# Late layers: the first weight piece of a stage starts its products with the input's high part, one wait per part

## The chip, the cores and the metric

The kernel runs on one core of one Trainium2 chip. The metric is device time in microseconds (us) of one execution, from which the median of several runs is taken. One execution has also been recorded by the hardware profiler; all rows below are from it. The engines are called PE (TensorE; PEld is its queue of weight loads), ACT (ScalarE), DVE (VectorE), POOL (GpSimd) and SP (SyncE, which here only issues transfers).

## The reference, cut to what matters

256 tokens of width 1024 go through a first block (state-space and attention mixers, then a mixture of 32 experts) and a second block of four layers. The change is in the second block:

```python
def second_block(x, ...):
    for i in range(4):
        g = norm_g[i]
        hn = _rms(x, g[0])
        m = mixer(hn)              # i = 0, 3: conv; 1: pool; 2: differential attention
        x = x + _rms(m, g[1])
        f = _swiglu(_rms(x, g[2]), ffn_w_gate[i], ffn_w_up[i], ffn_w_down[i])
        x = x + _rms(f, g[3])
```

A conv mixer begins with `hn @ w_in`, the attention mixer with `hn @ w_qkv`, and each feed-forward part with `hn @ ffn_w_gate`. All of it is float32 to within a tolerance.

## The kernel before, in words

**Stages.** The four layers run one after the other. Each has a mixer and a feed-forward part (FFN). A stage begins when the residual stream `x_t` (tokens on partitions) has been updated by DVE; PE turns it by 16 transposes (line 945), so that channels lie on partitions, in 8 chunks of 128 channels by 256 tokens, in PSUM. Seven of the eight stages then take this turned input straight into matrix products: the mixers of layers 0, 2 and 3, and the FFN of all four layers. The pool mixer of layer 1 works otherwise.

**High and low parts.** Float32 accuracy is got from reduced-precision (fp32r) matmuls by splitting both operands into a high part and a low remainder. For the input, ACT copies a chunk of PSUM, scaled by the norm's gain, into `h2[0]` (the high part, tile `x_parts`; shown on line 1506) and signals `late_h_high`; DVE then takes scaled chunk minus high part into `h2[1]` (the low part, here in `arena_parts`; shown on line 1683) and signals `late_h_low`. ACT's chunk c waits for DVE's chunk c-2, so the two engines walk through the 8 chunks nearly in step.

**Weights.** A piece is 128 x 2048 numbers (1 MB): 16 blocks of 128 x 128, two output halves m by eight chunks k. SP loads pieces into a ring of 6 slots, each transfer waiting until PE has read the piece six before (`late`). ACT makes the high part of each piece (line 1446, `ring_parts`), DVE the low part (line 427), and DVE signals `late_low`, for which PE waits in `late_weights`. Four pieces are split ahead.

**The products.** `product` (lines 522 to 526) issues three matmuls for a block: weights high by input high (line 524), weights high by input low (line 525), weights low by input high (line 526). A piece is 8 chunks x 2 halves x 3 = 48 matmuls of 256 columns. For the first piece of a stage, PE waits ahead of each chunk k for `late_h_low` to have counted chunk k; the high part is then there too. In a mixer this stands in `late_pair`, in an FFN in `hidden_pair` with `first`.

**After the first piece.** The norm's factor per token (one over the root mean square) isn't in the input but multiplied in later. ACT computes it after its 8 chunks (squares, line 1482; Ln, line 1487; Exp, line 1488), DVE makes two diagonal tiles of it (`lnv`, line 1680) and signals `diagonal_ready`, and PE spreads them over the partitions by two products with ones (`spread_rstd`, line 953), which stand in PE's order right behind the first piece. From then on PE goes through the stage's remaining pieces: 11 more in a conv mixer and then 4 of its output product, 32 more in an FFN.

The order on every engine is the one in which the code is written.

Of the kernel before, what the change touches and what calls it, by code (L numbers as in the profile page):

```python
# [19 lines left out]
KC = D // P  # L20
# [174 lines left out]
MIXER_H, FFN_H = (0, 0, 3, 5), (1, 2, 4, 6)  # L195
# [53 lines left out]
def build(nc, io):  # L249
    with ExitStack() as ctx:  # L250
        sems = {}

        def sem(name):
            if name not in sems:
                sems[name] = ctx.enter_context(nc.semaphore(name))
            return sems[name]
# [41 lines left out]
        def shaped(v, dims):  # L298
            if len(dims) == 2:
                return v.rearrange("p (a b) -> p a b", b=dims[1])  # L300
            if len(dims) == 3:
                return v.rearrange("p (a b c) -> p a b c", b=dims[1], c=dims[2])
            return v

        def view(at, *dims):
            return shaped(arena[:, at:at + int(np.prod(dims))], dims)

        def parts(at, *dims):

            return shaped(arena_parts[:, at:at + int(np.prod(dims))], dims)  # L310

        def pa(name, *dims):
            at, w = PAR.at[name]
            return shaped(par[:, at:at + w], dims)

        def co(name):
            at, w = CON.at[name]
            return con[:, at:at + w]
# [55 lines left out]
        cnt, extra, start, end_, exc = (view(16664 + n * E, E) for n in range(5))  # L374
# [15 lines left out]
        h2 = (shaped(x_parts[:], (KC, T)), parts(4096, KC, T))  # L390
# [23 lines left out]
        def halves(b, n=1):  # L414

            return psum[:, b:b + n, :].rearrange("p a (m t) -> p (a m) t", t=T)
# [14 lines left out]
        def wide(half):  # L431
            return slice(HALF * half, HALF * half + HALF)

        def tok(t):
            return slice(P * t, P * t + P)
# [78 lines left out]
        def _(pe):  # L514
            mm = nc.tensor.matmul
# [3 lines left out]
            def blocks_of(slot):  # L519
                return ring[:, slot, :].rearrange("p (b c) -> p b c", c=P)  # L520

            def product(out, w, a, start, stop, **more):

                mm(out, w[0], a[0], start=start, stop=False, **more)  # L524
                mm(out, w[0], a[1], start=False, stop=False, **more)  # L525
                return mm(out, w[1], a[0], start=False, stop=stop, **more)  # L526

            def slot_parts(n):

                return ring_parts[:, RAW + n % RAW, :], ring_parts[:, n % RAW, :]  # L530
# [11 lines left out]
            def next_slot():  # L542
# [10 lines left out]
               start=True, stop=True)  # L553
# [92 lines left out]
            for half in range(2):  # L646
                slot = next_slot()
                for k in range(4 * half, 4 * half + 4):
                    for t in range(TT):
                        last = mm(psum[:, t, :], h[:, k, t * P:(t + 1) * P], ring[:, slot, (k % 4) * 512:(k % 4 + 1) * 512],  # L650
                                  start=k == 0, stop=k == KC - 1)
# [101 lines left out]
            for k4 in range(2):  # L753
                pe.wait_ge(sem("merged"), 3 + k4)
                for m in range(2):
                    for k in range(4 * k4, 4 * k4 + 4):
                        last = mm(halves(0)[:, m, :], blocks_of(slot)[:, m * KC + k, :], h[:, k, :],
                                  start=k == 0 and m == 0, stop=k == KC - 1, skip_group_check=True)
# [15 lines left out]
            for k in range(KC):  # L774
                pe.wait_ge(sem("h_ready"), KC + k + 1)
                j = k % 4
                last = mm(psum[32 * j:32 * j + 32, 2, 0:T], pa("router_w", KC, E)[:, k, :], h[:, k, :],
                          start=k < 4, stop=k >= 4, skip_group_check=True, tile_position=(0, 32 * j))
            last.then_inc(sem("router_done"), 1)

            def turn_h(t, k):
                return turn(psum[:, 4 + 2 * t + k // 4, (k % 4) * P:(k % 4 + 1) * P], h[:, k, t * P:(t + 1) * P], ident)
# [5 lines left out]
            for t in range(TT):  # L788
                last = mm(psum[:, 2, T + t * E:T + (t + 1) * E], strips[:, t * P:(t + 1) * P], co("one_hot"),
                          start=True, stop=True)  # L790
# [3 lines left out]
            for k in range(KC):  # L794
                last = turn_h(1, k)
# [12 lines left out]
            for i, src in enumerate((posm, wts)):  # L808
                for t in range(TT):
                    last = turn(psum[0:E, 2, (2 * i + t) * P:(2 * i + t + 1) * P], src[:, t, :], ident)  # L810
# [95 lines left out]
            for t in range(TT):  # L906
                for half in range(2):
                    last = mm(psum[:, 2 * t + half, :], posw[0:E, T + t * P:T + (t + 1) * P], b_down[0:E, wide(half)],
                              start=True, stop=False, skip_group_check=True)
# [47 lines left out]
            def late_weights(n, more=0):  # L957

                pe.wait_ge(late_low, more + (n + 1))
                return two_blocks(n)  # L960
# [6 lines left out]
            def bank_of_pair(reader):  # L967

                n = len(pair_readers)
                if n >= 2:  # L970
                    pe.wait_ge(*pair_readers[n - 2])
                pair_readers.append((sem(reader), 1 + sum(r[0] is sem(reader) for r in pair_readers)))
                return n % 2

            def two(pair_, *at_):
                return tuple(p[(slice(None),) + at_] for p in pair_)

            def late_pair(src, reader, ready=None):

                bank = bank_of_pair(reader)  # L980
                w = late_weights(at["late"])
                for k in range(KC):
                    if ready is not None:
                        pe.wait_ge(ready[0], ready[1] + k + 1)
                    for m in range(2):
                        last = product(halves(bank)[:, m, :], two(w, m * KC + k), two(src, k),
                                       start=k == 0 and m == 0, stop=k == KC - 1, skip_group_check=True)
                last.then_inc(late, 1)
                at["late"] += 1
# [138 lines left out]
            def ffn(layer):  # L1128
                n0 = at["late"]
                it = layer * FC2  # L1130

                def hidden_pair(n, i, buf, more=0, first=False):

                    for half in range(2):
                        w = late_weights(n + half, more)
                        for k in range(KC):
                            if first and half == 0:
                                pe.wait_ge(sem("late_h_low"), FFN_H[layer] * KC + k + 1)
                            for m in range(2):
                                last = product(halves(4 + 2 * half + buf)[:, m, :], two(w, m * KC + k), two(h2, k),  # L1140
                                               start=k == 0 and m == 0, stop=k == KC - 1, skip_group_check=True)
                        last.then_inc(late, 1)
                        if first and half == 0:
                            spread_rstd(3)

                def back(n, i, buf, more=0, begin=False, end=False):

                    pe.wait_ge(sem("f_low"), i)
                    late_weights(n, more)
                    w = slot_parts(n)  # L1150
                    order = [(t, half, k) for k in range(2) for t, half in REGIONS]
                    if end:
                        order = [(t, half, k) for t, half in REGIONS for k in range(2)]
                    for t, half, k in order:
                        last = product(psum[:, 2 * t + half, :], two(f_parts, buf, k, tok(t)),
                                       two(w, slice(k * D + half * HALF, k * D + (half + 1) * HALF)),
                                       start=begin and k == 0, stop=end and k == 1, skip_group_check=True)
                        if end and k and (t, half) != REGIONS[-1]:
                            last.then_inc(sem("out_done"), 1)
                    last.then_inc(late, 1)  # L1160

                hidden_pair(n0, it + 1, 0, first=True)
                hidden_pair(n0 + 2, it + 2, 1)
                back(n0 + 4, it + 1, 0, begin=True)
                n = n0 + FFN_HEAD
                with pe.Fori(0, FFN_TRIPS) as i:
                    hidden_pair(n, i * 2 + (it + 3), 0, i * FFN_BODY)
                    back(n + 2, i * 2 + (it + 2), 1, i * FFN_BODY)
                    hidden_pair(n + 3, i * 2 + (it + 4), 1, i * FFN_BODY)
                    back(n + 5, i * 2 + (it + 3), 0, i * FFN_BODY)  # L1170
                n = n0 + FFN_PIECES - FFN_TAIL
                hidden_pair(n, it + FC2, 0)
                back(n + 2, it + FC2 - 1, 1)
                back(n + 3, it + FC2, 0, end=True)
                at["late"] = n0 + FFN_PIECES

            for layer in range(LAYERS):
                ready = (sem("late_h_low"), MIXER_H[layer] * KC)
# [15 lines left out]
            for i, (t, half) in enumerate(REGIONS):  # L1194
                pe.wait_ge(sem("xt_ready"), 4 * (RESULTS - 1) + i + 1)
                for c in range(4):
                    last = turn(psum[:, 4 + 2 * t + half, tok(c)], x_t[:, t, (4 * half + c) * P:(4 * half + c + 1) * P], ident)
# [1232 lines left out]
```

## Time and profile before

| | us |
|---|---|
| median of 3 runs | 2422.86 |
| the three runs | 2422.68, 2422.86, 2426.01 |
| the profiled execution | 2423.9 |
| its span, first to last instruction | 2422.1 |
| mean granted clock of PE, share of full | 0.986 |
| PE busy in the span | 2315.6 (96%) |
| DVE busy, ACT busy | 1048.4 (43%), 691.4 (29%) |

The span is what the trace explains; about 1.8 us of the profiled execution's own time lie around it. The second block's layers take the span from about 1300 us to its end. The granted clock is given as a share of full speed: 1 is the level of 2.4 GHz, 0.5 that of 1.2 GHz.

### The profile page before, as it was taken

Reading aid. Unit: us, or ns where it says so; the run is one execution under the profiler, and the core shown is the slowest. Engines: PE = TensorE matmul, PEld = TensorE weight load, DVE = VectorE, ACT = ScalarE, POOL = GpSimd, SP = SyncE. Lnnn points to the kernel's source line nnn. Section 1 sums busy time; section 2 is a strip of 40 time slices with the busy share of each in tenths; the row PEclk is TensorE's granted clock in tenths of the full one; section 3 lists DMA queues with packets and bytes.
Section 4 is the critical chain, followed back from the end, with each engine's and each line's share of the span. In section 5 each row is a group of like instructions: output and inputs, shape, how many; then the busy total and the mean of one; then the engine's idle time right before and its main releaser. Section 6 shows DMA issues by size and latency. Waiting matters only on the chain.

```text
span 2422.1 us, 34200 instructions
## 1 busy us (share of the span) xinstructions
PE 2315.6 (96%) x13529; PEld 1558.5 (64%) x13530; DVE 1048.4 (43%) x1491; ACT 691.4 (29%) x945; POOL 4.9 (0%) x6
## 2 busy tenths in 40 slices
PE   6999899999999999999997999979999999999999
PEld 4667733333333333333335999969989899999998
DVE  7665241111111111111115765556565655576654
ACT  2122221110101001111005353354443544454443
POOL 0000000000000000000000000000000000000000
PEclk8999999999999999999998999989999999999999
DMA  9366379979999999799996555535555245544552
GB/s 367 115 226 253 133 291 422 422 320 422 422 422 422 422 422 421 331 422 422 422 422 237 187 201 180 187 126 200 184 189 182 95 176 190 185 174 172 191 184 94
DMA packets 93888, 657.03 MB, mean 271 GB/s; under 512 B 10308, under 2 KB 13144, under 8 KB 14840
## 3 DMA queue, kind: packets, MB, share of 16 engines
q1 hardware_dynamic: 91104, 648.19, 67.9%
q10 hardware_dynamic: 2712, 7.82, 1.0%
q8 instruction: 53, 0.87, 0.1%
q14 instruction: 19, 0.16, 0.0%
HBM read 654.84 MB, written 1.13 MB: 271 GB/s over the span
## 4 chain that ended last, share of the span: by engine, by line
PE 78%; DMA 16%; DVE 2%; ACT 2%; issue 1%; SPq 1%; ACTq 0%; DVEq 0%
PE psum L841 14%; DMA ring<-in_w_exp 13%; PE psum L525 13%; PE psum L524 13%; PE psum L526 13%; PE psum L865 6%; PE psum L592 3%; PE psum L693 2%; PE psum L818 2%; PE psum L875 2%; PE psum L731 1%; DMA ring<-in_w_ada 1%; DVE arena L1683 1%; PE psum L855 1%; DMA ring<-in_w_ffn 1%
## 5 line engine op out<-in xcount | busy, mean ns | idle before, releaser
L427 DVE TENSOR_TENSOR ring_parts<-ring,ring_parts 128x2048 fp32r<-128x2048 f32 x181 | 414.2, 2291 | 302.3 <-ACT ring_parts L1446 297.6
L524 PE MATMUL psum<-x_parts,ring_parts 128*128 128x256 f32 x1920 | 540.0, 281 | 3.6 <-DVE arena_parts L1683 3.6
L525 PE MATMUL psum<-arena_parts,ring_parts 128*128 128x256 f32 x1920 | 541.7, 282 | 0.0
L526 PE MATMUL psum<-x_parts,ring_parts 128*128 128x256 f32 x1920 | 538.0, 280 | 0.0
L841 PE MATMUL psum<-ring,arena 128*64 128x512 f32 x2176 | 484.8, 596 | 22.5 <-DMA ring<-in_w_exp 22.5
L524 PEld LDWEIGHTS psum<-x_parts,ring_parts 128*128 128x128 f32 x1920 | 362.5, 189 | 7.0 <-issue 5.4
L1446 ACT ACTIVATE ring_parts<-ring 128x2048 fp32r<-128x2048 f32 x181 | 342.3, 1906 | 83.9 <-DMA ring<-in_w_mix 54.3
L526 PEld LDWEIGHTS psum<-x_parts,ring_parts 128*128 128x128 f32 x1920 | 363.3, 189 | 0.0
L525 PEld LDWEIGHTS psum<-arena_parts,ring_parts 128*128 128x128 f32 x1920 | 361.9, 188 | 1.7
L841 PEld LDWEIGHTS psum<-ring,arena 128*64 128x64 f32 x2176 | 154.3, 137 | 310.8 <-issue 310.8
L1680 DVE TENSOR_SCALAR arena<-psum 128x512 f32<-128x512 f32 x68 | 47.0, 692 | 626.7 <-ACT arena L1424 450.9
L865 PE MATMUL psum<-ring,arena 128*64 128x512 f32 x1088 | 241.0, 595 | 0.0
L526 PE MATMUL psum<-ring_parts,arena_parts 128*128 128x512 f32 (+1 forms) x592 | 210.4, 355 | 0.0
L524 PE MATMUL psum<-ring_parts,arena_parts 128*128 128x512 f32 (+1 forms) x496 | 179.7, 362 | 0.0
L525 PE MATMUL psum<-ring_parts,arena_parts 128*128 128x512 f32 (+1 forms) x496 | 179.6, 362 | 0.0
L865 PEld LDWEIGHTS psum<-ring,arena 128*64 128x64 f32 x1088 | 75.1, 137 | 161.7 <-issue 160.9
L526 PEld LDWEIGHTS psum<-ring_parts,arena_parts 128*128 128x128 f32 x592 | 111.6, 189 | 16.6
L1393 ACT ACTIVATE arena<-psum 128x512 f32<-128x512 f32 x35 | 20.9, 597 | 318.6 <-PE psum L818 318.6
L1677 DVE TENSOR_TENSOR arena<-psum,rstd_x 128x512 f32<-128x512 f32 x112 | 77.1, 688 | 66.8 <-PE psum L526 66.6
L524 PEld LDWEIGHTS psum<-ring_parts,arena_parts 128*128 128x128 f32 x496 | 93.5, 189 | 13.8
L525 PEld LDWEIGHTS psum<-ring_parts,arena_parts 128*128 128x128 f32 x496 | 93.5, 189 | 13.8
L1432 ACT ACTIVATE arena<-psum 128x512 f32<-128x512 f32 x34 | 20.3, 598 | 237.8 <-PE psum L865 237.8
(270 smaller groups left out, 1944.6 us busy)
## 6 DMA issues: line engine op xcount, KB each, us to landing
ring<-in_w_exp SPq DMA_DIRECT2D x384, 1024.0 KB, 18.0
ring<-in_w_ffn SPq DMA_DIRECT2D x132, 1024.0 KB, 4.8
ring<-in_w_mix SPq DMA_DIRECT2D x49, 1024.0 KB, 4.8
ring<-in_w_ada SPq DMA_DIRECT2D x24, 1024.0 KB, 6.4
ring<-in_w_in SPq DMA_DIRECT2D x16, 1024.0 KB, 9.8
arena<-gain_scratch ACTq DMA_DIRECT2D x10, 512.0 KB, 3.5
ring<-in_w_out SPq DMA_DIRECT2D x4, 1024.0 KB, 4.8
ring<-in_w_attn SPq DMA_DIRECT2D x2, 1024.0 KB, 4.8
```

The costliest lines, as they stand in the source:

```text
L427: return engine.tensor_tensor(ring_parts[:, s, :], ring[:, s, :], ring_parts[:, RAW + s, :], ALU.subtract)
L524: mm(out, w[0], a[0], start=start, stop=False, **more)
L525: mm(out, w[0], a[1], start=False, stop=False, **more)
L526: return mm(out, w[1], a[0], start=False, stop=stop, **more)
L592: last = mm(halves(n % 2)[:, m, :], blocks_of(slot)[:, m * KC + k, :], src[:, k, :], start=k == 0, stop=k == KC - 1)
L693: last = mm(halves(0)[:, m, :], blocks_of(slot)[:, m * KC + k, :], h[:, k, :], start=k == 0, stop=k == KC - 1)
L818: last = mm(psum[side(half), 6, :], sel[:, t, :], h_tok[:, t, half * HALF:(half + 1) * HALF], start=t == 0, stop=t == TT - 1, skip_group_c ...
L841: last = mm(psum[side(half), bank, :], hg[:, k, n, :], w[half][:, k * HALF:(k + 1) * HALF], start=False, stop=n == 1 and k == 3, skip_grou ...
L865: last = mm(psum[side(half), 7, :], act_t[:, f % 4, f // 4, :], w[:, (2 * k + half) * HALF:(2 * k + half + 1) * HALF], start=f == 0, stop= ...
L875: last = mm(psum[:, 2 * t + half, :], sel_t[side(half), tok(t)], y_tok[side(half), :], start=False, stop=False, skip_group_check=True)
L1446: go(ring_parts[:, RAW + s, :], ring[:, s, :], ACT.Copy).then_inc(late_high, 1)
L1677: return v.tensor_tensor(out, a, b, op)
```

## The change

`first_products` is new, and takes the place of `product` for the first piece of the seven stages. For a chunk k, PE now waits for `late_h_high` of the chunk, issues the four matmuls that read the input's high part (both halves m, weights high and weights low), then waits for `late_h_low` of the chunk and issues the two matmuls that read the input's low part. The number of matmuls, their operands and the PSUM regions are as before; the order of the additions and the waits differ. ACT, DVE, SP and POOL keep their programs.

```diff
+            def first_products(outs, ws, a, k, low):
+
+                for m in range(2):
+                    mm(outs[m], ws[m][0], a[0], start=k == 0 and m == 0, stop=False, skip_group_check=True)
+                    mm(outs[m], ws[m][1], a[0], start=False, stop=False, skip_group_check=True)
+                pe.wait_ge(low[0], low[1] + k + 1)
+                for m in range(2):
+                    last = mm(outs[m], ws[m][0], a[1], start=False, stop=k == KC - 1, skip_group_check=True)
+                return last
...
                     if ready is not None:
-                        pe.wait_ge(ready[0], ready[1] + k + 1)
+                        pe.wait_ge(sem("late_h_high"), ready[1] + k + 1)
+                        last = first_products([halves(bank)[:, m, :] for m in range(2)], [two(w, m * KC + k) for m in range(2)],
+                                              two(src, k), k, ready)
+                        continue
...
                             if first and half == 0:
-                                pe.wait_ge(sem("late_h_low"), FFN_H[layer] * KC + k + 1)
+                                pe.wait_ge(sem("late_h_high"), FFN_H[layer] * KC + k + 1)
+                                last = first_products([halves(4 + buf)[:, m, :] for m in range(2)],
+                                                      [two(w, m * KC + k) for m in range(2)], two(h2, k), k,
+                                                      (sem("late_h_low"), FFN_H[layer] * KC))
+                                continue
```

The first place is PE at the start of a stage's first piece, here in the conv mixer of layer 0: the last transposes, then the first chunk's six matmuls and the next one's first. `x_parts` is the input's high part, `arena_parts` its low part. Before:

```order
L945 MATMUL psum<-con,arena 128x128 x3
L524 MATMUL psum<-x_parts,ring_parts 128x256 [waits late_h_low,late_weights_low]
L525 MATMUL psum<-arena_parts,ring_parts 128x256
L526 MATMUL psum<-x_parts,ring_parts 128x256
L524 MATMUL psum<-x_parts,ring_parts 128x256
L525 MATMUL psum<-arena_parts,ring_parts 128x256
L526 MATMUL psum<-x_parts,ring_parts 128x256
L524 MATMUL psum<-x_parts,ring_parts 128x256 [waits late_h_low]
```

And on PE at the same place after the change, where lines 978 and 979 are weights high and weights low by input high, and line 982 is weights high by input low:

```order
L945 MATMUL psum<-con,arena 128x128 x3
L978 MATMUL psum<-x_parts,ring_parts 128x256 [waits late_h_high,late_weights_low]
L979 MATMUL psum<-x_parts,ring_parts 128x256
L978 MATMUL psum<-x_parts,ring_parts 128x256
L979 MATMUL psum<-x_parts,ring_parts 128x256
L982 MATMUL psum<-arena_parts,ring_parts 128x256 [waits late_h_low]
L982 MATMUL psum<-arena_parts,ring_parts 128x256
L978 MATMUL psum<-x_parts,ring_parts 128x256 [waits late_h_high]
```

The wait for the low part has moved behind four matmuls of the same chunk, and one for the high part stands where it was.

The second place is PE at the end of that first piece, where the spreading of the norm's factor and the next piece follow. Before:

```order
L524 MATMUL psum<-x_parts,ring_parts 128x256
L525 MATMUL psum<-arena_parts,ring_parts 128x256
L526 MATMUL psum<-x_parts,ring_parts 128x256
L953 MATMUL psum<-lnv,con 128x128 [waits diagonal_ready]
L953 MATMUL psum<-lnv,con 128x128
L524 MATMUL psum<-x_parts,ring_parts 128x256 [waits late_weights_low]
```

And on PE at the same place after the change:

```order
L979 MATMUL psum<-x_parts,ring_parts 128x256
L982 MATMUL psum<-arena_parts,ring_parts 128x256 [waits late_h_low]
L982 MATMUL psum<-arena_parts,ring_parts 128x256
L953 MATMUL psum<-lnv,con 128x128 [waits diagonal_ready]
L953 MATMUL psum<-lnv,con 128x128
L524 MATMUL psum<-x_parts,ring_parts 128x256 [waits late_weights_low]
```

Nothing moved behind the piece: the wait for `diagonal_ready` and the next piece's wait stand in the same order.

## Rows read from the trace of the kernel before

**Rows 1.** The page's part 4: the chain that ended last, by engine.

```profile
PE 78%; DMA 16%; DVE 2%; ACT 2%; issue 1%; SPq 1%; ACTq 0%; DVEq 0%
```

**Rows 2.** Waits of PE, 1305 us on: us in total, times, longest.

```profile
PE psum L945 <- DVE arena L1683: 16.1, 11, 6.2
PE psum L524 <- DVE arena_parts L1683: 3.6, 7, 0.6
```

**Rows 3.** Seven first pieces: window, its us, busy times, PEclk, DMA share, GB/s.

```profile
1306.17:1312.47 6.30, 6.30 (x49) 6.30 (x50) 3.39 (x11) 4.08 (x10) 0.00 (x0) 0.90 0.13 44
1403.63:1409.33 5.70, 5.70 (x49) 5.70 (x50) 3.36 (x9) 4.10 (x10) 0.00 (x0) 1.00 0.06 9
1623.34:1629.71 6.37, 6.37 (x48) 6.37 (x49) 3.35 (x9) 4.08 (x10) 0.00 (x0) 0.88 0.16 59
1815.10:1820.83 5.73, 5.73 (x49) 5.73 (x50) 3.36 (x9) 4.08 (x10) 0.00 (x0) 1.00 0.06 16
1939.26:1946.36 7.10, 7.10 (x48) 7.10 (x49) 3.36 (x9) 4.09 (x10) 0.00 (x0) 0.79 0.21 74
2132.01:2137.74 5.73, 5.72 (x48) 5.73 (x49) 3.41 (x11) 4.09 (x10) 0.00 (x0) 1.00 0.05 19
2228.19:2233.92 5.73, 5.73 (x48) 5.73 (x49) 3.36 (x9) 4.08 (x10) 0.00 (x0) 1.00 0.00 0
```

**Rows 4.** Timeline, start of layer 0's FFN: start, duration, instruction, idle before.

```profile
1402.50 0.84 ACT L1506 ACTIVATE x_parts<-psum,par 128x256 fp32r<-128x256 f32 x2 [1.01 <-PE psum L945]
1403.00 0.88 DVE L1683 SCALAR_TENSOR_TENSOR arena_parts<-psum,par,x_parts 128x256 fp32r<-128x256 f32 x2 [0.65 <-ACT x_parts L1506]
1403.58 0.87 ACT L1506 ACTIVATE x_parts<-psum,par 128x256 fp32r<-128x256 f32 x2 [0.25 <-DVE arena_parts L1683]
1403.60 0.19 PEld L524 LDWEIGHTS psum<-x_parts,ring_parts 128*128 128x128 f32 x1 [0.78 <-issue]
1403.63 0.36 PE L524 MATMUL psum<-x_parts,ring_parts 128*128 128x256 f32 x1 [0.57 <-DVE arena_parts L1683]
1403.83 0.28 PE L525 MATMUL psum<-arena_parts,ring_parts 128*128 128x256 f32 x1
```

**Rows 5.** Input's parts by line and tile: ns of one, min/median/max.

```profile
L1506 ACT ACTIVATE x_parts<-psum,par x56: 464/475/478, 1305.0 to 2230.7; 128x256 fp32r<-128x256 f32 x56
L1683 DVE SCALAR_TENSOR_TENSOR arena_parts<-psum,par,x_parts x56: 473/482/485, 1305.5 to 2231.2; 128x256 fp32r<-128x256 f32 x56
```

**Rows 6.** Timeline, end of the same first piece.

```profile
1408.26 0.48 DVE L1680 TENSOR_SCALAR lnv<-con,stats 128x128 f32<-128x128 f32 x2 [1.12 <-ACT stats L1488]
1409.21 0.53 PEld L953 LDWEIGHTS psum<-lnv,con 128*128 128x128 f32 x4
1409.33 0.60 PE L953 MATMUL psum<-lnv,con 128*128 128x128 f32 x4
1409.69 0.36 PE L524 MATMUL psum<-x_parts,ring_parts 128*128 128x256 f32 x1
```

**Rows 7.** Timeline, first piece of layer 0's conv mixer.

```profile
1306.94 0.41 PE L524 MATMUL psum<-x_parts,ring_parts 128*128 128x256 f32 x1
1307.16 0.41 PE L525 MATMUL psum<-arena_parts,ring_parts 128*128 128x256 f32 x1
...
1310.79 0.48 DVE L1680 TENSOR_SCALAR lnv<-con,stats 128x128 f32<-128x128 f32 x2 [1.12 <-ACT stats L1488]
...
1312.47 0.61 PE L953 MATMUL psum<-lnv,con 128*128 128x128 f32 x4
```

**Rows 8.** Lines 524 and 525, weight loads of 1403.5 to 1409.3 us, ns.

```profile
L524 PEld LDWEIGHTS psum<-x_parts,ring_parts x16: 186/188/189, 1403.6 to 1408.9; 128*128 128x128 f32 x16
...
L525 PEld LDWEIGHTS psum<-arena_parts,ring_parts x16: 187/188/189, 1403.7 to 1409.0; 128*128 128x128 f32 x16
```

**Rows 9.** Line 1138, the explicit wait instruction of an FFN's first chunk.

```profile
L1138 PEldq EVENT_SEMAPHORE  x4: 51/51/51, 1403.5 to 2228.1; - x4
```

**Rows 10.** Timeline of DVE, the first weight split after that FFN's start.

```profile
1413.68 2.29 DVE L427 TENSOR_TENSOR ring_parts<-ring,ring_parts 128x2048 fp32r<-128x2048 f32 x1 [4.94 <-ACT ring_parts L1446]
```

## The prediction

> **What bounds the kernel now.** I read the page's chain of waits first: 78% of the chain that ended last is PE, DVE and ACT have 2% each [rows 1]. So what shortens a stretch in which PE waits counts, and what happens beside a busy PE doesn't. Next I asked what PE waits for in the second block, from 1305 us on [rows 2]. The reader should see two things. PE never waits there for a weight piece or a transfer. And line 524, the first product of a first piece, waited for the input's low part seven times, 3.6 us in all and 0.6 us at most. These seven are the only waits that the change can touch; the larger ones at the transposes (16.1 us) lie ahead of it.
>
> **One start, step by step.** At layer 0's FFN [rows 4], ACT starts the first high chunk at 1402.50 and needs 0.475 for it [rows 5], so it is there at 1402.98; DVE starts on the low part at 1403.00 and needs 0.48, so that is there at 1403.48. PE's weight load starts at 1403.60, 0.12 later, and its second matmul at 1403.83. Matmuls follow each other at about 0.118: 5.70 us for 48 plus the start, [rows 3] (48 x 0.1175 = 5.64).
>
> After the change the first load waits for the high chunk alone: 1402.98 + 0.12 = 1403.10, **0.50 us earlier**. Then four matmuls take 0.47, and the load for the fifth would come at about 1403.57. The low chunk is there at 1403.48, so the new wait costs from nothing to 0.03 (with the same 0.12 of reaction, 1403.60). At later chunks neither part is late: ACT makes two chunks in 1.08 (1402.50 to 1403.58 [rows 4]), 0.54 each, DVE follows at the same pace, and PE needs 6 x 0.118 = 0.71 for one. So PE ends the 48 matmuls 0.47 to 0.50 earlier.
>
> **What is late next.** Behind the piece PE spreads the norm's factor, and waits for DVE's diagonal tiles. ACT and DVE don't wait for PE in this stretch, so the tiles stay where they are: 1408.26 + 0.48 = 1408.74 [rows 6]. PE's load for them now starts at 1409.21 [rows 6]; it could start at 1408.74 + 0.12 = 1408.86, and no sooner. The weight load that no longer hides behind a matmul puts the first matmul some 0.11 behind its start, as at the piece's start (1403.60 to 1403.71; the second matmul, 1403.83 [rows 4], less one spacing). That is 1408.97 in place of 1409.33. The piece is 0.5 earlier, but what follows only **0.36 to 0.37**; some 0.1 becomes a new wait, for the diagonal. This holds for the four starts that run at the full clock (granted clock 1.00 in [rows 3]).
>
> **The three slow starts.** In the windows with 0.90, 0.88 and 0.79 [rows 3] PE begins at the lower level, 1.2 GHz, after the idle time at the transposes; there matmuls follow each other at 0.21 to 0.22 (1306.94 to 1307.16 [rows 7]). If the rise to 2.4 GHz comes at the same moment as now, then the 0.50 us that PE starts earlier are spent at the slow pace: they do 0.50 / 0.213 = 2.35 matmuls, which saves 2.35 x 0.1175 = **0.28** at the full pace. The diagonal is no limit here: in layer 0's mixer it is ready at 1311.27 and PE needs it at 1312.47 [rows 7], 1.2 later. If the rise came with the work instead, it would be 0.50.
>
> The Trainium skill ("TensorE: Matmul & The Clock Gate", part on the HAM clock gate) says that the monitor behind the clock is free-running and doesn't restart with the kernel. By that rule the rise stays put, and a slow start gives 0.28 rather than 0.50; whether the trace agrees can't be read from one execution, and the sum above doesn't need the rule, since I take the lower end as the one that assumes nothing about the chip following the code.
>
> **Added waits.** 8 waits for the high part come on top of the 8 for the low part in each of 7 stages, 56 in all. Waits that are met already show no cost between chunks of the first piece (the whole of it fits 48 even spacings, [rows 3]). Bounds: nothing, or the 51 ns of an explicit wait instruction [rows 9] each, 56 x 0.051 = 2.9 us. I take nothing, since the present eight waits sit on their instructions and leave the spacing even. No gain is possible from them.
>
> **The parted pair.** Before, lines 524 and 525 used the same weight block one behind the other; now another block lies between. Both have a load of their own of 188 ns, the same for the one that repeats a block as for the one that doesn't [rows 8], 49 or 50 loads for 48 or 49 matmuls [rows 3]. So nothing was saved by the neighbourhood, and nothing is lost: zero.
>
> The Trainium skill (same page, "What happens when you issue a matmul") states that loading is decoupled so that one load can serve many matmuls, a rule that speaks for keeping equal blocks together; here the trace shows a load for each, so the rule has nothing to act on.
>
> **Does the rest follow?** All that comes later in a stage hangs on PE: transfers wait for PE's `late`, splits wait for transfers. The weights have slack: the first split after the start ends at 1413.68 + 2.29 = 1415.97 [rows 10], and PE wants that piece, the fifth, at about 1409.69 + 3 x 5.64 = 1426.6. So each stage's gain goes through to the next.
>
> **Sum.** 4 x 0.37 + 3 x 0.28 = 1.48 + 0.84 = 2.3 us. The profiled execution's span would go from 2422.1 to 2419.8, its own time from 2423.9 to 2421.6. It lay 1.0 above the median of the three runs; on the median, 2422.86 - 2.3 = 2420.5. All this is 0.1%; a measurement of this kernel can tell about 0.2% (4.8 us) from no change.
>
> **The rivals.**
> - *The full shift*: each start gives 0.50, as the diagonal wouldn't bind and the clock rose with the work: 3.5 us, 2419.4. Against it stands 1408.74 in [rows 6]. Chance 0.10.
> - *Fewer slow starts*: work reaches the stages 0.3 to 2 us earlier, and the clock's level at each start is settled anew. If all three slow starts ran as a fast one, 0.57 + 0.64 + 1.37 = 2.6 us more would go ([rows 3] against 5.73): 2417.9. For it: layers 0 and 3 have the same mixer, and one started slow and one fast. Chance 0.12.
> - *More slow starts*, the same mechanism the other way: two fast starts becoming like the slowest (7.10 for 5.73) cost 2.7 us: 2423.3, slightly slower than before. From two such starts on, the sign turns; all seven like the slowest would cost 4 x 1.37 + 0.80 + 0.73 = 7.0, which gives 2427.6, so this alone hardly passes 0.2%. Chance 0.09.
> - *The added waits cost*: 51 ns each, 2.9 us, all in the first pieces: 2423.4. From 0.041 us a wait (2.3 / 56) the change is a loss. Against it: the even spacing. Or the gain is taken up further on, say by a DVE queue at the stage's end: 2422.9. Chance 0.10 together.
> - *The parted pair costs after all*: 16 more block changes in a piece, 112 in all, each a load of 188 less a spacing of 118 that no longer hides, 0.07: 7.8 us, 2428.4, slower than before by 0.23%. It decides from 0.02 us a change. Against it: loads repeat already and their length is the same [rows 8]. Chance 0.03.
> - *It doesn't do what it says*: the low part isn't last at the start, since the weights' low part stands in the same wait. Then nothing moves: 2422.9. Against it: PE is released 0.12 behind the low chunk, and the releaser that the trace names is that chunk, seven times [rows 2, 4]. Chance 0.02.
>
> **How the numbers follow.** The forecast has 0.54. The range takes in the full shift, fewer slow starts and one execution-to-execution step on either side: 2417.5 to 2424.0; by itself the forecast would lie in 2419.4 to 2421.9 (gains of 3.5 to 1.0). Faster by over 0.2% (below 2418.0) needs the fewer slow starts nearly in full: 0.06. Slower by over 0.2% (above 2427.7) needs the parted pair or a run of slow starts: 0.04. The rest, 0.90, is within 0.2%.
>
> **What would show it.** Right: PE's first matmul of each of the seven pieces starts about 0.63 behind ACT's first high chunk in place of 1.13; its releaser is line 1506 and not line 1683; a small wait, about 0.1, appears at line 953 in the full-clock stages and none in the slow ones; the first piece lasts 5.75 to 5.85 at full clock (starting 0.50 earlier, ending at the diagonal), with slow spacings of 0.21 and fast ones of 0.118 as before. Wrong: spacing over 0.12 between lines 978, 979 and 982 at full clock (waits or block changes cost), a wait of more than 0.05 at line 982, other stages at the lower clock than the three of now, or an equal PE start with `late_weights_low` as releaser.

## The result, and the profile after

| | before | after |
|---|---|---|
| median, us | 2422.61 (22 runs, 2419.72 to 2430.75) | 2418.24 (22 runs, 2412.2 to 2422.47) |
| ratio, 95% interval | | 0.9978 (0.9972 to 0.9985) |
| profiled execution: span, granted clock | 2422.1, 0.986 | 2414.3, 0.988 |

The kernel is faster by 0.22% (by the interval, 0.15% to 0.28%), 4.4 us by the medians and 5.4 by the means: about twice the forecast's 2.3, and at the edge of the 0.2% within which I had put nine chances in ten. By these runs alone it can't be told on which side of that edge it lies.

The two spans differ by 7.8 us, but that is no measure of the change. ACT's first high chunk in the second block starts at 1305.03 in one profile and at 1300.56 in the other, so 4.5 us of the 7.8 arose in code that the change doesn't touch. From there to the end the two profiles differ by 3.3 us.

The page's chain that ended last, after, is as in [rows 1]:

```profile
PE 79%; DMA 16%; DVE 2%; ACT 2%; issue 1%; SPq 1%; ACTq 0%; DVEq 0%
```

The waits of PE from 1300 us on, after (us in total, times, longest), answer to [rows 2]. The seven waits for the low part, 3.6 us, are gone, and none has come in their place (the second line is the pool mixer's wait, which was 6.0 before too):

```profile
PE psum L945 <- DVE arena L1700: 16.4, 11, 6.2
PE psum L1013 <- DVE arena L1697: 6.0, 1, 6.0
```

The start of layer 0's FFN in the timeline, after (start, duration, instruction, idle before), answers to [rows 4]:

```profile
1397.09 0.84 ACT L1523 ACTIVATE x_parts<-psum,par 128x256 fp32r<-128x256 f32 x2 [1.01 <-PE psum L945]
1397.59 0.88 DVE L1700 SCALAR_TENSOR_TENSOR arena_parts<-psum,par,x_parts 128x256 fp32r<-128x256 f32 x2 [0.65 <-ACT x_parts L1523]
1397.67 0.19 PEld L978 LDWEIGHTS psum<-x_parts,ring_parts 128*128 128x128 f32 x1 [0.26 <-issue]
1397.70 0.35 PE L978 MATMUL psum<-x_parts,ring_parts 128*128 128x256 f32 x1
...
1398.14 0.31 PEld L982 LDWEIGHTS psum<-arena_parts,ring_parts 128*128 128x128 f32 x2
...
1398.26 0.40 PE L982 MATMUL psum<-arena_parts,ring_parts 128*128 128x256 f32 x2
1398.38 0.19 PEld L978 LDWEIGHTS psum<-x_parts,ring_parts 128*128 128x128 f32 x1
```

PE's first product comes 0.61 us behind ACT's first chunk, where it was 1.13. The low chunk is ready at 1397.59 + 0.48 = 1398.07, and its weight load starts at 1398.14, when its turn comes; nothing waits there. The idle time of 0.57 ahead of the first product is gone.

The end of the same piece, after, answers to [rows 6]:

```profile
1402.85 0.48 DVE L1697 TENSOR_SCALAR lnv<-con,stats 128x128 f32<-128x128 f32 x2 [1.11 <-ACT stats L1505]
...
1403.38 0.52 PEld L953 LDWEIGHTS psum<-lnv,con 128*128 128x128 f32 x4
1403.45 0.64 PE L953 MATMUL psum<-lnv,con 128*128 128x128 f32 x4
```

The diagonal is ready at 1403.33 and its load starts at 1403.38. It does bind, as forecast, but the load starts 0.05 behind the signal and not 0.12.

The seven first pieces, after (window, its us, busy times, granted clock as the third number from the end), answer to [rows 3]:

```profile
1301.18:1307.74 6.56, 6.56 (x49) 6.56 (x49) 3.92 (x12) 4.36 (x11) 0.00 (x0) 0.86 0.05 21
1397.70:1403.45 5.75, 5.75 (x48) 5.75 (x49) 3.88 (x10) 4.36 (x11) 0.00 (x0) 1.00 0.00 0
1615.98:1623.71 7.73, 7.73 (x49) 7.73 (x49) 3.88 (x10) 4.34 (x11) 0.00 (x0) 0.71 0.24 86
1808.63:1814.39 5.76, 5.76 (x48) 5.76 (x49) 3.88 (x10) 4.35 (x11) 0.00 (x0) 1.00 0.01 3
1932.37:1938.10 5.73, 5.73 (x49) 5.73 (x49) 3.88 (x10) 4.36 (x11) 0.00 (x0) 1.00 0.08 31
2123.07:2129.96 6.89, 6.89 (x50) 6.89 (x49) 3.87 (x12) 4.29 (x11) 0.00 (x0) 0.82 0.11 46
2220.09:2225.84 5.75, 5.75 (x48) 5.75 (x49) 3.88 (x10) 4.35 (x11) 0.00 (x0) 1.00 0.00 0
```

The slow starts are others than before: layer 2's FFN (fifth line) now runs at the full clock, layer 3's mixer (sixth) doesn't. So at these two the level isn't a property of the stage. Layer 0's mixer and layer 1's FFN (first and third line) are slow in both profiles.

### The profile page after: what moved, and what is told of

It is laid out like the page before. It is cut to its first block, busy times and chain, and to the rows that moved or that the text cites. A ratio compares the mean times of both kernels' runs of the same rounds, so it can differ in the third digit from the quotient of the medians.

```text
span 2414.3 us, 34200 instructions
## 1 busy us (share of the span) xinstructions
PE 2311.6 (96%) x13529; PEld 1557.1 (64%) x13530; DVE 1048.5 (43%) x1491; ACT 691.0 (29%) x945; POOL 4.9 (0%) x6
## 3 DMA queue, kind: packets, MB, share of 16 engines
HBM read 654.84 MB, written 1.13 MB: 272 GB/s over the span
## 4 chain that ended last, share of the span: by engine, by line
PE 79%; DMA 16%; DVE 2%; ACT 2%; issue 1%; SPq 1%; ACTq 0%; DVEq 0%
PE psum L841 14%; DMA ring<-in_w_exp 14%; PE psum L525 13%; PE psum L524 13%; PE psum L526 13%; PE psum L865 6%; PE psum L592 3%; PE psum L693 2%; PE psum L818 2%; PE psum L875 2%; PE psum L731 1%; DMA ring<-in_w_ada 1%; DVE arena L1700 1%; PE psum L855 1%; DMA ring<-in_w_ffn 1%
## 5 line engine op out<-in xcount | busy, mean ns | idle before, releaser
L525 PE MATMUL psum<-arena_parts,ring_parts 128*128 128x256 f32 x1808 | 508.7, 281 | 0.0
L524 PE MATMUL psum<-x_parts,ring_parts 128*128 128x256 f32 x1808 | 507.1, 280 | 0.0
L526 PE MATMUL psum<-x_parts,ring_parts 128*128 128x256 f32 x1808 | 506.1, 280 | 0.0
L524 PEld LDWEIGHTS psum<-x_parts,ring_parts 128*128 128x128 f32 x1808 | 340.2, 188 | 1.6
L526 PEld LDWEIGHTS psum<-x_parts,ring_parts 128*128 128x128 f32 x1808 | 341.1, 189 | 0.0
L525 PEld LDWEIGHTS psum<-arena_parts,ring_parts 128*128 128x128 f32 x1808 | 339.5, 188 | 1.7
```

## The experiments

Theory: the gain is the earlier start at seven places, and what exceeds the forecast is PE's clock, which is lower less often when PE stands idle for a shorter time. Rivals: the new order or another program layout brings the rest; or the start itself is worth more than the rows say.

I measure a start by the time from ACT's first high chunk to the first product of the second weight piece, line 524 behind the spreading: 7.19 to 7.25 us before at the full clock (1409.69 - 1402.50 = 7.19, [rows 4, 6]).

### The order alone

```diff
-                        pe.wait_ge(sem("late_h_high"), ready[1] + k + 1)
+                        pe.wait_ge(sem("late_h_low"), ready[1] + k + 1)
...
-                                pe.wait_ge(sem("late_h_high"), FFN_H[layer] * KC + k + 1)
+                                pe.wait_ge(sem("late_h_low"), FFN_H[layer] * KC + k + 1)
...
-                pe.wait_ge(low[0], low[1] + k + 1)
```

> The changed kernel with its order of matmuls (four by the input's high part, then two by the low part), but the wait for the chunk's low part stands ahead of all six, as before the change. Theory 'earlier start': all of the gain comes from PE beginning 0.5 us earlier at seven places, so this is the kernel before within 1 us: ratio 0.9996 to 1.0004, first product 1.13 to 1.14 us behind ACT's first high chunk. Rival 'order or layout': the new order of blocks, or merely another program, gives what exceeds the forecast; then this is some 2 us faster, ratio 0.9990 to 0.9993. Rival 'parted pair costs': ratio over 1.001.

Measured: 2423.05 us, ratio 0.9999 (0.9990 to 1.0008). The first product is 1.14 us behind ACT's chunk, and a full-clock start takes 7.24 to 7.25. A full-clock start takes as long as before, so the order of blocks and the new program do nothing at the starts. The time alone is less sharp: it leaves room for 2 us either way. The gain at the starts is the earlier first product.

### The change once more, and both once more for a profile

> The changed kernel once more, for a second profile. All theories: ratio 0.997 to 0.999. Theory 'clock': its slow starts fall on other stages than in the first profile, since the level at a start isn't tied to a stage; at the full level a start saves 0.42 to 0.47 us and at the lower level 0.26 to 0.28 up to the second piece. Theory 'fixed': the same stages are slow again (the mixer of layer 0, the feed-forward parts of layers 1 and, new, the mixer of layer 3).

> The kernel before once more, for a profile. Theory 'clock': besides layer 0's mixer and layer 1's feed-forward part, none to two of the other five starts are slow, not always the same; a full-clock start reaches its second piece's products at 7.19 to 7.25 us. Ratio 1.000.

> The changed kernel once more, for a profile. Theory 'clock': besides the two starts that were slow in every profile, none or one of the other five is slow; a full-clock start reaches its second piece's products at 6.76 to 6.77 us. Ratio 0.997 to 0.999, mean granted clock of the runs 0.987 to 0.988.

Measured: the change again 0.9977 (0.9966 to 0.9987) and 0.9985 (0.9976 to 0.9994), the kernel before again 1.0000 (0.9990 to 1.0011). Full-clock starts take 6.76 to 6.77 us after, 7.19 to 7.25 before: **0.42 to 0.48 us each**. In layer 0's mixer, slow in all profiles of either kernel, the three profiles that wait for the low part (before, the order alone, before again) have 7.80, 7.84 and 7.88, the three of the change 7.55, 7.67 and 7.58: 0.24 less in the mean. Layer 1's FFN, slow in all of them too, shows no clear difference: 7.78 to 8.16 against 7.78 to 8.72.

Added up over the seven starts, these times are 53.2, 51.9 and 54.4 us in the three profiles that wait for the low part and 51.3, 49.4 and 49.2 in the three of the change: 3.2 less in the mean. What is left of the second block takes 1063.3 us in the mean of the first three and 1063.7 in that of the others. So the profiles show the gain at the starts, and none elsewhere.

The other five starts, in the kernel before's second profile (second and fourth to seventh line are those five):

```profile
1301.24:1307.63 6.39, 6.38 (x48) 6.39 (x49) 3.40 (x11) 4.09 (x10) 0.00 (x0) 0.89 0.14 45
1397.77:1403.46 5.69, 5.69 (x49) 5.69 (x50) 3.35 (x9) 4.07 (x10) 0.00 (x0) 1.00 0.04 9
1618.01:1624.68 6.67, 6.67 (x49) 6.67 (x50) 3.36 (x9) 4.08 (x10) 0.00 (x0) 0.84 0.22 70
1810.08:1815.82 5.74, 5.74 (x48) 5.74 (x49) 3.36 (x9) 4.08 (x10) 0.00 (x0) 1.00 0.04 11
1934.28:1941.47 7.19, 7.19 (x48) 7.19 (x49) 3.36 (x9) 4.08 (x10) 0.00 (x0) 0.77 0.17 68
2126.95:2133.46 6.51, 6.51 (x48) 6.51 (x49) 3.40 (x11) 4.08 (x10) 0.00 (x0) 0.87 0.17 53
2223.92:2229.65 5.73, 5.73 (x48) 5.73 (x49) 3.35 (x9) 4.07 (x10) 0.00 (x0) 1.00 0.00 0
```

Two of them are slow here, one in the first profile of before, none in that of the order alone: 3 of 15. After the change it is one, none and none: 1 of 15. That would point the way of the theory, but is too few to show it, and the profile of the kernel with the change in the feed-forward parts alone (last experiment) goes against it. There the FFNs of layers 2 and 3, which start early, are slow, and the mixers of layers 2 and 3, which start late, aren't (the two slow windows):

```profile
1936.52:1943.79 7.27, 7.27 (x48) 7.27 (x49) 3.88 (x10) 4.36 (x11) 0.00 (x0) 0.77 0.21 82
2225.61:2232.12 6.51, 6.51 (x49) 6.51 (x49) 3.88 (x10) 4.35 (x11) 0.00 (x0) 0.87 0.00 0
```

With it the counts are 3 of 17 for late starts and 3 of 18 for early ones. The profiles don't show that the change makes slow starts rarer.

The runs' own granted clocks say a little more. Over all runs that list one (98 of the kernel before, 40 of the changed one):

| | mean us | mean granted clock |
|---|---|---|
| before, 98 runs | 2422.5 (standard error 0.3) | 0.98658 (0.00012) |
| changed, 40 runs | 2417.8 (0.3) | 0.98720 (0.00018) |

A fit of time on clock over the runs of all kernels here, each kernel with its own constant, gives 1.77 us for 0.001 of clock. So of the 4.7 us, 0.0006 x 1770 = 1.1 us are the clock, give or take 0.4, and 3.6 (standard error 0.3) are left at equal clock. The runs were made on several occasions, and those don't agree on the clock: on the two on which both kernels' clocks are listed, the changed kernel's is higher by 0.0016 and by 0.0002 (0.0004 each), with 5.5 and 4.0 us less time. The clock's share is therefore likely, and its size uncertain.

### The start half a microsecond later

```diff
                     dve.wait_ge(sem("late_h_high"), at["h"] + c + 1)
+                    if c == 0:
+                        step(stt(twice[:], halves(bank, 4)[:, place_of(c), :], scales[:, c:c + 1], h2[0][:, c, :],
+                                 ALU.mult, ALU.subtract))
```

> The kernel before, with the low part of each stage's first chunk computed twice by DVE (the first time into a tile that nothing reads), so that PE's first product comes 0.5 to 0.6 us later at the seven starts: the change's step, the other way. Theory 'every half microsecond at a start costs about 0.46, more or less the clock': 3.2 to 4.8 us slower, ratio 1.0013 to 1.0020, mean granted clock of the runs at or below the 0.9862 of the kernel before. Rival 'the start is worth what was forecast': 2.3 us, ratio 1.0010. Rival 'the start hardly matters': 1.0003 or less.

Measured: 2430.95 us, ratio 1.0033 (1.0021 to 1.0045): 8.5 us by the medians, more than any theory had. The windows of its first pieces show why:

```profile
1304.13:1311.78 7.65, 7.65 (x48) 7.65 (x49) 3.39 (x11) 4.08 (x10) 0.00 (x0) 0.72 0.18 69
1402.71:1410.52 7.81, 7.81 (x48) 7.81 (x49) 3.36 (x9) 4.08 (x10) 0.00 (x0) 0.70 0.21 67
1624.98:1632.63 7.65, 7.65 (x48) 7.65 (x49) 3.35 (x9) 4.08 (x10) 0.00 (x0) 0.72 0.28 101
1818.51:1824.25 5.74, 5.74 (x48) 5.74 (x49) 3.35 (x9) 4.08 (x10) 0.00 (x0) 1.00 0.07 17
1943.25:1950.52 7.27, 7.27 (x48) 7.27 (x49) 3.36 (x9) 4.08 (x10) 0.00 (x0) 0.77 0.22 71
2136.50:2144.36 7.86, 7.86 (x48) 7.86 (x49) 3.39 (x11) 4.07 (x10) 0.00 (x0) 0.70 0.20 67
2236.07:2243.66 7.59, 7.59 (x48) 7.59 (x49) 3.35 (x9) 4.08 (x10) 0.00 (x0) 0.73 0.00 0
```

Six of seven starts begin at the lower clock. PE's first product is 1.66 us behind ACT's first chunk, 0.52 later than before, and the one full-clock start takes 7.76, 0.53 more. At the six that begin at the lower clock the delay falls into the stretch at half speed, where by the prediction's own working half a microsecond is worth 0.28, so the delay itself is about 0.53 + 6 x 0.28 = 2.2 us. The rest of the 8.5, about 6, is clock: the mean granted clock of its runs is 0.9830 against 0.9866, and 0.0036 x 1770 = 6.4. So the time at which PE starts moves the clock, and a longer wait can cost more than its length.

How it does so is seen in part. In three of the six, the first line of each pair below ends at ACT's first chunk, and the granted clock (third number from the end) is 0.50 already; the second line begins at PE's first product:

```profile
1400.55:1401.05 0.50, 0.50 (x4) 0.26 (x3) 0.21 (x1) 0.00 (x0) 0.00 (x0) 0.50 0.71 295
1402.71:1407.30 4.59, 4.59 (x21) 4.59 (x22) 2.87 (x7) 4.08 (x10) 0.00 (x0) 0.50 0.00 0
2134.45:2134.84 0.39, 0.39 (x3) 0.20 (x2) 0.13 (x1) 0.00 (x0) 0.00 (x0) 0.50 1.05 441
2136.50:2141.20 4.70, 4.70 (x22) 4.70 (x23) 2.96 (x8) 4.07 (x10) 0.00 (x0) 0.50 0.00 0
2233.45:2234.41 0.96, 0.96 (x6) 0.95 (x6) 0.42 (x1) 0.00 (x1) 0.00 (x0) 0.50 0.57 239
2236.07:2240.20 4.13, 4.13 (x19) 4.13 (x20) 2.87 (x7) 3.66 (x9) 0.00 (x0) 0.50 0.00 0
```

The clock had fallen before the wait that this kernel adds, so the added wait didn't bring the fall there. But the lower level lasts 4.1 to 4.7 us into these pieces, and only 1.8 to 3.2 us into three pieces of before's two profiles (layer 2's FFN in both, layer 3's mixer in the second). Why the clock fell in more stages than in the profiles of before is open.

### The same delay, with PE at work

The same edit of DVE's code, in the changed kernel.

> The changed kernel with the low part of each stage's first chunk computed twice by DVE, as in late_low. PE's first four products still come 0.62 us behind ACT's first chunk, but then PE waits some 0.4 to 0.5 us for the low part, so the first piece ends about where it does in the kernel before, or 0.1 us later. The idle time of PE up to there is about that of the kernel before; only its place differs. Theory 'what counts is how much PE stands idle around a start': time and mean granted clock of the kernel before plus at most 1 us, ratio 1.0000 to 1.0005, clock 0.986 to 0.987, far from the 1.0033 and 0.983 of late_low. Rival 'the delay of the low parts itself costs, whatever PE does meanwhile': ratio 1.001 or more, clock near 0.984.

Measured: 2420.44 us, ratio 0.9997 (0.9987 to 1.0006), mean granted clock 0.9869: the first theory held. A full-clock start takes 7.29 us; four of the seven starts were slow in its profile. The timeline of layer 0's FFN shows the wait of the weight loads in its new place, behind four products and 0.44 us long (the line numbers are one higher than in the changed kernel: 979 and 980 are the products with the input's high part, 983 that with the low part):

```profile
1400.22 0.35 PE L979 MATMUL psum<-x_parts,ring_parts 128*128 128x256 f32 x1
...
1401.16 0.30 PEld L983 LDWEIGHTS psum<-arena_parts,ring_parts 128*128 128x128 f32 x2 [0.44 <-DVE arena_parts L1701]
```

DVE's extra work costs 2.5 us by the medians and 3.0 by the means over the changed kernel (2418.0 as the median of its third set), against 8.5 over the kernel before. So the late low part alone doesn't bring the lower clock, and that rival is out. What does is narrowed down to how long PE stands idle, not settled further: ahead of the low part's product in layer 0's FFN the weight loads stand idle for 0.26 and 0.44 us here and for 0.78 in the kernel before, 0.26 in the changed one, and the mean clocks of the three on the same occasion are 0.9869, 0.9868 and 0.9870, which no standard error (0.0002 to 0.0003) parts. Only the half microsecond on top of the kernel before's wait shows a clear loss of clock.

### Idle PE kept at work

```diff
+            def filler(bank, n):
+                for _ in range(n):
+                    mm(psum[:, bank, 0:T], fill_t[:, 0:P], fill_t[:], start=True, stop=True)
...
                 for i, (t, half) in enumerate(REGIONS):
+                    if i == 0:
+                        filler(bank, 30 if k == 2 * POOL_LAYER + 1 else 6)
+                    if i == 2:
+                        filler(bank + 3, 3)
```

> The kernel before, with idle PE given matmuls that nothing reads: 6 of 256 columns ahead of the first transposes of a stage, 3 ahead of the third group, 24 ahead of the pool mixer's input and 30 ahead of layer 1's feed-forward part, in a PSUM bank that the transposes overwrite. Theory 'clock': idle time of PE at the stages' ends brings the lower clock and that is what the starts lose; then the seven starts run at 2.4 GHz and the kernel is 2 to 3 us faster, ratio 0.9988 to 0.9992. Rival 'filler is in the way': matmuls at the lower level delay the transposes, ratio 1.000 to 1.001, or slow starts remain.

> The changed kernel with the same filling. With all seven starts at the full clock each saves 0.42 to 0.47 us, so it should be 2.9 to 3.3 us below the filled kernel before (theory 'clock and shift'), near 2416.5, ratio 0.9975 to 0.998. Rival 'something else': the distance between the two filled kernels is 4.4 us or more, as without filling; then the clock isn't what exceeds the forecast.

In these two kernels the three matmuls of the second kind overwrite a chunk of the turned input, so the values that follow are others; every instruction is still issued.

Measured: 2420.89, ratio 0.9988 (0.9979 to 0.9997), on the kernel before, and 2417.09, 0.9973 (0.9963 to 0.9983), on the changed one. The mean granted clocks are 0.9894 and 0.9893, equal to each other. With the clock made equal, the change is worth 3.8 us by the medians and 3.4 by the means (standard error 0.8), near the 3.6 at equal clock above. Without filling it was 5.5 by the means on the same occasion; the two don't differ clearly, and the rival with 4.4 or more isn't excluded. I had expected all seven starts to reach the full clock, and this did not happen: layer 0's mixer and layer 1's FFN stayed slow (9.20 and 9.00 us in the filled kernel before).

A second form, which uses only banks that have been read, fills more (40 and 28 matmuls at the long waits):

> The changed kernel with more filling: 40 matmuls ahead of the second block's first transposes, 28 ahead of the pool mixer's input and of layer 1's feed-forward part, 3 ahead of each chunk of the pool's input, 6 ahead of the first transposes elsewhere, and 3 ahead of the third group into a bank whose content has been read. Theory 'slow starts are the rest': layer 0's mixer and layer 1's feed-forward part, which were slow in every profile so far, now start at the full clock and save 0.6 to 1.5 us each: 1 to 2.5 us below the changed kernel, ratio 0.9966 to 0.9974 against the kernel before. Rival 'filling doesn't keep the clock' or is in the way: at or above the changed kernel, 0.9977 or more.

Measured: 2420.77, ratio 0.9991 (0.9982 to 0.9999), slower than the changed kernel although its mean granted clock is the highest of all, 0.9910. The expectation fell: at layer 0's mixer and layer 1's FFN the starts still take 7.51 and 8.12, and the matmuls are in the way. The stretch from layer 0's FFN to layer 1's, with the pool mixer, took 221.5 us in its profile, and 219.6, 219.9 and 218.3 in those of the changed kernel. A higher clock is worth nothing when it is bought with matmuls that the path waits for.

The narrowest form fills only the last gap, ahead of the first product:

```diff
                 for k in range(KC):
+                    if ready is not None and k == 0:
+                        filler(bank, 3)
                     if ready is not None:
```

The FFN's first piece has the same three ahead of its chunk 0.

> The kernel before, with three matmuls of 256 columns that nothing reads between the last transposes and the first product of a first piece, 0.35 us of the 0.57 us in which PE stands idle there; their PSUM bank is cleared by the first product. The first product stays where it was. Theory 'less idle time there means fewer slow starts': mean granted clock of the runs rises from 0.9862 to about 0.987, and the time falls by 1 to 1.5 us, ratio 0.9994 to 0.9996. Rival 'the clock doesn't care for so little': clock and time as before, ratio 0.9998 to 1.0002.

Measured: 2422.18, ratio 0.9995 (0.9986 to 1.0003), mean granted clock 0.9867. Neither moved by more than its uncertainty; inconclusive. The first product didn't quite stay where it was: it came 1.05 us behind ACT's first chunk in five stages and 1.20 in two, where it had been 1.14. One of the five other starts was slow in its profile, layer 2's mixer.

### A part of it alone

```diff
-                        pe.wait_ge(sem("late_h_high"), ready[1] + k + 1)
-                        last = first_products([halves(bank)[:, m, :] for m in range(2)], [two(w, m * KC + k) for m in range(2)],
-                                              two(src, k), k, ready)
-                        continue
+                        pe.wait_ge(ready[0], ready[1] + k + 1)
```

> The change in the four feed-forward parts alone; the three mixers as before. Theory 'each start gives the same share': four sevenths of what all seven give, 2.5 to 3 us, ratio 0.9987 to 0.9990; first products 0.62 us behind ACT's first chunk in four stages and 1.14 in three. Rival 'one of the kinds carries it': near 0.998 (the feed-forward parts) or near 0.9998 (the mixers).

Measured: 2421.74, ratio 0.9992 (0.9982 to 1.0003). The interval holds both the four sevenths and the rival that the mixers carry it; only the other rival, that the feed-forward parts carry all of it, is disfavoured. In the profile the feed-forward parts of layers 0 to 3 start at 0.62 us and the mixers at 1.14, as written. Besides layer 0's mixer and layer 1's FFN, two early starts and no late one were slow in it.

## Why the prediction was right or wrong, point by point

- **PE starts 0.50 earlier.** Right: 0.52 (1.14 to 0.62), and the releaser is no longer the low part. The trace names no releaser in its place ("issue"), where I had looked for line 1506, the high part.
- **The new wait for the low part costs 0 to 0.03.** Right: the load of line 982 waits for nothing.
- **Added waits and the parted pair cost nothing.** Right. Products follow each other at 0.11 to 0.12 over lines 978, 979 and 982, which bears on both. The order alone, 0.9999, bears on the parted pair only, since it has no more waits than before.
- **What follows a full-clock start comes 0.36 to 0.37 earlier, since the diagonal is late next.** Wrong in size. It is 0.42 to 0.48, 0.46 in the mean. The diagonal does bind, but I had taken PE's reaction to it, 0.12, from the wait at the piece's start; here the load comes 0.05 behind the signal. The 0.12 at the start comprise a wait instruction of its own, 0.05 long [rows 9], which stands only where two signals are waited for. That makes 0.42. The rest is that I worked from the quickest of the four full-clock starts, 7.19; the other three took 7.23 (their pieces 5.73 and not 5.70 [rows 3]).
- **A slow start gives 0.28.** Right in size in the one of the two stages where it could be compared, 0.24 in layer 0's mixer; layer 1's FFN scatters too much. The rise to 2.4 GHz didn't come earlier with the work: in layer 0's mixer the granted clock rises 2.4 to 2.5 us behind ACT's first chunk in the three profiles that wait for the low part, and 2.4 to 2.7 in the three of the change. By the rule of the Trainium skill ("TensorE: Matmul & The Clock Gate", part on the HAM clock gate) that the monitor is free-running, it shouldn't; the 0.24 agrees.
- **Four full-clock and three slow starts, as in the one profile of before.** This is the step that failed, together with the size of the diagonal's term above. I took the levels of that execution as given, so that the sum held nothing for a change of clock, and priced such a change as an even gamble in two rivals (0.12 for fewer slow starts, 0.09 for more). The clock isn't independent of the start: with the start 0.52 later the mean granted clock falls by 0.0036, about 6 us, and with the start 0.52 earlier it was higher by 0.0006, worth 1.1 us (0.4). That the earlier start does this by making slow starts rarer isn't shown; the counts in the profiles are level.
- **The sum.** Five starts at 0.46 and two at 0.24 make 2.8, 0.5 more than forecast; with the clock's 1.1 it is 3.9. The 138 runs of both kernels differ by 4.7, with a standard error of 0.4. What is left, 0.8, is open: at equal clock 3.6 (0.3) stand against 2.8, on the two occasions with both kernels' clocks 3.2 (0.4), and the profiles show nothing gained outside the starts.
- **The chances.** "Within 0.2%" had 0.90, but its edge lay only 2.5 us beyond the forecast, two terms of the sum were too low, and the measured ratio lies at that edge. The range of 2417.5 to 2424.0 held the median.
- **Weights and transfers follow.** Right: no wait of PE for either in the second block.

## What to carry to other kernels

When PE waits for the last of several operands, order its products by when their operands arrive; here a start 0.52 us earlier was worth 0.46 us on the path where the stage ran at the full clock, and 0.24 in one that began at the lower. If such a wait ends an idle stretch of PE, its length may not be its price: the products behind it can run at half the clock, and one profile doesn't tell how often. Seven delays of 0.52 us cost 8.5 us here. Filling idle PE with matmuls that nothing reads raised the clock and not the speed in the fuller form; moving real products into the gap shortened the time.

## What the runs showed of the hardware that was not expected

The pace of matmuls at the full clock isn't one number. In 50 us of layer 0's mixer, PE fully busy and the granted clock 1.00, the first profile of before holds 427 matmuls, that of the changed kernel 431 (117.1 and 116.0 ns each):

```profile
1315.00:1365.00 50.00, 50.00 (x427) 50.00 (x426) 38.59 (x49) 18.85 (x16) 0.00 (x0) 1.00 0.52 185
```

```profile
1311.00:1361.00 50.00, 50.00 (x431) 50.00 (x430) 39.05 (x50) 19.28 (x16) 0.00 (x0) 1.00 0.52 184
```

The pace holds through the 12 pieces of the mixer's first product, is worth about 0.6 us there (576 matmuls), and falls either way in profiles of either kernel: before again, the start half a microsecond later and the change's third profile have the quicker one in this mixer, the order alone and the change's second the slower one. It isn't an effect of the change, but it makes the difference of two single profiles, 0.94 us for this stage, look like more than the 0.25 at its start. Its cause was not looked for.
